# A two-layer decoder trunk with routed experts: where returned rows are added in the last expert round, and which banks sum its result

### Which function is being tuned?

```python
def swiglu(h, w_gate, w_up, w_down):
    return (jax.nn.silu(h @ w_gate) * (h @ w_up)) @ w_down

def moe_swiglu(h, w_router, w_gate, w_up, w_down):
    ...
    top_v, top_e = lax.top_k(logits, TOP_K)
    gates = jax.nn.softmax(top_v, axis=-1)
    ...
    yb = lax.map(expert_block, (buf.reshape(nblk, MOE_BLOCK, D), blk_e))
    y = yb.reshape(P, D)[dest] * g_sorted[:, None].astype(t.dtype)
    out = jax.ops.segment_sum(y, tok_sorted, num_segments=N)

def reference(...):
    ...
    x = x + moe_swiglu(rms_norm(x, g_ffn[layer]), w_router[j], w_gate_moe[j], w_up_moe[j], w_down_moe[j])
    return rms_norm(x, g_final)
```

### Which lines change?

The four additions of returned rows, and the wait for the gathers, move on VectorE from between the splits of the last round to behind its last split. The last round's down product is summed in banks 1 and 3 (the second banks of the gate and up columns) instead of 6 and 7; the instructions that open, read and free these banks follow.

```diff
+YLAST = (GATE + 1, UP + 1)
...
 # ScalarE
-            act.activation(y_hi[0], bank[YB][:].rearrange("p (c n) -> p c n", c=4), ACT.Copy).then_inc(yh_done, 1)
+            act.activation(y_hi[0], bank[YLAST[0]][:].rearrange("p (c n) -> p c n", c=4), ACT.Copy).then_inc(yh_done, 1)
...
 # VectorE
             for g in range(2, 7):
                 split_to(start + 2 * (g - 2) + 2 + SPL)
                 hidden_lo(g + 1)
-                if g == 2:
-                    dve.wait_ge(y_back, 16 * 2 * TT)
-                if g < 6:
-                    r, t = (g - 2) // 2, g % 2
+            split_to(start + DOWN)
+            dve.wait_ge(y_back, 16 * 2 * TT)
+            for r in range(2):
+                for t in range(TT):
                     link(dve.scalar_tensor_tensor(X[:, t, :], back[t][r], row_f[:, 3, t, r:r + 1], X[:, t, :],
                                                   ALU.mult, ALU.add))
-            split_to(start + DOWN)
             dve.wait_ge(last_done, TT + 1)
-            saw_product(YB, YB + 1)
-            for m in range(2):
+            saw_product(*YLAST)
+            for m, b in enumerate(YLAST):
                 dve.wait_ge(yh_done, m + 1)
-                dve.tensor_tensor(y_lo[m], bank[YB + m][:].rearrange("p (c n) -> p c n", c=4), y_hi[m].bitcast(F32),
-                                  ALU.subtract).then_inc(free[YB + m], 1)
+                dve.tensor_tensor(y_lo[m], bank[b][:].rearrange("p (c n) -> p c n", c=4), y_hi[m].bitcast(F32),
+                                  ALU.subtract).then_inc(free[b], 1)
...
 # TensorE
             expert_transposes(1, into=1)
-            open_bank(YB)
-            open_bank(YB + 1)
+            for b in YLAST:
+                open_bank(b)
             for j in range(DOWN - 1):
-                down_unit(j, into=1)
+                down_unit(j, into=1, to=YLAST)
                 if j % 2 and j // 2 + 2 < FB:
                     expert_transposes(j // 2 + 2, into=1)
             last_down_unit()
```

More of the change, by code:

```diff
@@ L1080, in _ @@
             act.wait_ge(y_half, 1)
-            act.activation(y_hi[0], bank[YB][:].rearrange("p (c n) -> p c n", c=4), ACT.Copy).then_inc(yh_done, 1)
+            act.activation(y_hi[0], bank[YLAST[0]][:].rearrange("p (c n) -> p c n", c=4), ACT.Copy).then_inc(yh_done, 1)
             act.wait_ge(unit_done, unit_at(start + DOWN))
-            act.activation(y_hi[1], bank[YB + 1][:].rearrange("p (c n) -> p c n", c=4), ACT.Copy).then_inc(yh_done, 1)
-            saw_product(YB, YB + 1)
+            act.activation(y_hi[1], bank[YLAST[1]][:].rearrange("p (c n) -> p c n", c=4), ACT.Copy).then_inc(yh_done, 1)
+            saw_product(*YLAST)
             def part_square(t, m):
@@ L2020, in down_units, with down_unit @@
                     last.then_inc(unit_done, 1)
-            def down_unit(j, small=False, into=0):
+            def down_unit(j, small=False, into=0, to=(YB, YB + 1)):
                 g, u = j // 2, j % 2
@@ L2036, in down_unit @@
                         if small:
-                            last = pair(bank[YB + m][:], h_hi[:, hp, hs], w_hi[:, s, ws], w_lo[:, s, ws], first, fin)
+                            last = pair(bank[to[m]][:], h_hi[:, hp, hs], w_hi[:, s, ws], w_lo[:, s, ws], first, fin)
                         else:
-                            last = triple(bank[YB + m][:], h_hi[:, hp, hs], h_lo[:, hp, hs], w_hi[:, s, ws],
+                            last = triple(bank[to[m]][:], h_hi[:, hp, hs], h_lo[:, hp, hs], w_hi[:, s, ws],
                                           w_lo[:, s, ws], first, fin)
@@ L2051, in last_down_unit @@
                         ws = slice(c * D + m * BLK, c * D + (m + 1) * BLK)
-                        last = triple(bank[YB + m][:], h_hi[:, 1, hs], h_lo[:, 1, hs],
+                        last = triple(bank[YLAST[m]][:], h_hi[:, 1, hs], h_lo[:, 1, hs],
                                       w_hi[:, s, ws], w_lo[:, s, ws], False, c == 1)
@@ L2379, in _ @@
                               y_hi[m], start=True, stop=False)
-                drained(YB + m)
+                drained(YLAST[m])
                 for t in range(TT):
```

### What does the profiler show before the change?

One profiled execution on the slowest core, in us unless ns is written; L12 is line 12 of the kernel. 1 busy time (PEld: TensorE's weight loads), 2 busy tenths in 40 slices (PEclk: granted clock), 3 DMA queues, 4 the chain that ended last, 5 costly groups with the idle time before them and its releaser, 6 DMA issues.

```text
span 1453.5 us, 19359 instructions
## 1 busy us (share of the span) xinstructions
PE 1403.7 (97%) x6739; PEld 1155.7 (80%) x6739; DVE 1207.9 (83%) x1504; ACT 1001.9 (69%) x1280; POOL 122.4 (8%) x185
## 2 busy tenths in 40 slices
PE   8999999999999999999999999999999999999967
PEld 6768888888988888888888788888888778787745
DVE  7776554544887689999999999999999989998947
ACT  7556444444632577888888877888888878887835
POOL 1000400000243065000000000000000000000010
PEclk9999999999999999999999999999999999999979
DMA  9515797554543459999999999999999999999971
GB/s 335 188 59 172 276 412 275 185 180 156 175 145 117 159 195 394 391 413 407 395 413 407 413 393 407 402 395 409 410 396 409 409 388 412 408 414 404 409 267 75
DMA packets 135743, 460.33 MB, mean 317 GB/s; under 512 B 9192, under 2 KB 18464, under 8 KB 121312
## 3 DMA queue, kind: packets, MB, share of 16 engines
q1 hardware_dynamic: 126752, 433.09, 77.7%
q0 software_dynamic: 7168, 25.43, 4.8%
q10 hardware_dynamic: 1728, 0.59, 0.2%
HBM read 438.37 MB, written 20.71 MB: 316 GB/s over the span
## 4 chain that ended last, share of the span: by engine, by line
PE 67%; DVE 13%; DMA 7%; issue 4%; ACT 3%; POOL 0%; DVEq 0%; ACTq 0%; SPq 0%; POOLq 0%
PE bank L1795 19%; PE bank L1797 19%; PE bank L1796 19%; DVE w_lo L1161 5%; DVE w_lo L1156 5%; DMA raw<-in_w_up_moe_dram 3%; DMA raw<-in_w_gate_moe_dram 2%; PE bank L1801 2%; PE bank L1802 2%; PE bank L2000 1%; ACT w_hi L742 1%; PE bank L2175 1%; DMA raw<-in_w_down_moe_dram 1%; ACT w_hi L747 1%; DVE t_hi L1658 1%
## 5 line engine op out<-in xcount | busy, mean ns | idle before, releaser
L742 ACT ACTIVATE w_hi<-raw 128x1024 fp32r<-128x1024 f32 x411 | 436.3, 1062 | 374.3 <-PE bank L1797 329.0
L1156 DVE TENSOR_TENSOR w_lo<-raw,w_hi 128x1024 fp32r<-128x1024 f32 x411 | 503.3, 1225 | 152.7 <-ACT w_hi L742 150.1
L1161 DVE TENSOR_TENSOR w_lo<-raw,w_hi 128x1024 fp32r<-128x1024 f32 x411 | 504.4, 1227 | 0.6 <-ACT w_hi L747 0.6
L1795 PE MATMUL bank<-w_hi,t_hi 128*128 128x512 f32 (+1 forms) x1088 | 430.5, 396 | 3.4 <-DVE w_lo L1156 2.0
L747 ACT ACTIVATE w_hi<-raw 128x1024 fp32r<-128x1024 f32 x411 | 430.4, 1047 | 0.8 <-DMA raw<-in_w_in_attn_dram 0.8
L1796 PE MATMUL bank<-w_lo,t_hi 128*128 128x512 f32 (+1 forms) x1088 | 421.7, 388 | 0.0
L1797 PE MATMUL bank<-w_hi,t_hi 128*128 128x512 f32 x672 | 262.3, 390 | 0.0
L1795 PEld LDWEIGHTS bank<-w_hi,t_hi 128*128 128x128 f32 x1088 | 204.9, 188 | 46.2 <-issue 3.7
L1796 PEld LDWEIGHTS bank<-w_lo,t_hi 128*128 128x128 f32 x1088 | 204.7, 188 | 40.8 <-issue 1.0
L1795 PE MATMUL bank<-w_hi,h_hi 128*128 128x512 f32 x408 | 165.2, 405 | 20.5 <-DVE w_lo L1156 13.8
L1797 PE MATMUL bank<-w_hi,t_lo 128*128 128x512 f32 (+1 forms) x472 | 182.4, 386 | 0.0
(11 more groups left out here) (345 smaller groups left out, 1342.5 us busy)
## 6 DMA issues: line engine op xcount, KB each, us to landing
raw<-in_w_gate_moe_dram SPq DMA_DIRECT2D x112, 1024.0 KB, 12.6
raw<-in_w_up_moe_dram SPq DMA_DIRECT2D x112, 1024.0 KB, 12.4
raw<-in_w_down_moe_dram SPq DMA_DIRECT2D x112, 1024.0 KB, 12.6
raw<-in_w_in_rec_dram SPq DMA_DIRECT2D x16, 1024.0 KB, 5.7
raw<-in_w_gate_dense_dram SPq DMA_DIRECT2D x14, 1024.0 KB, 5.2
raw<-in_w_up_dense_dram SPq DMA_DIRECT2D x14, 1024.0 KB, 5.3
raw<-in_w_down_dense_dram SPq DMA_DIRECT2D x14, 1024.0 KB, 5.0
raw<-in_w_in_attn_dram SPq DMA_DIRECT2D x8, 1024.0 KB, 14.8
```

The lines of the kernel that those rows point to most:

```text
L742: act.activation(w_hi[:, (u - 1) % SPL, half], raw[:, r, half], ACT.Copy).then_inc(hi_half, 1)
L1156: dve.tensor_tensor(w_lo[:, s, half], raw[:, r, half], w_hi[:, s, half].bitcast(F32), ALU.subtract).then_inc(lo_half, 1)
L1161: dve.tensor_tensor(w_lo[:, s, half], raw[:, r, half], w_hi[:, s, half].bitcast(F32), ALU.subtract).then_inc(lo_done, 1)
L1795: pe.matmul(o, lh, rh, start=start, stop=False)
```

### What were the times without the change?

| what | value |
|---|---|
| time, median of 3 runs | 1455.68 us (1454.31 to 1455.74) |
| profiled execution: its own time, its span | 1454.98 us, 1453.5 us |
| TensorE matmul busy | 1403.7 us, 97% |
| VectorE busy | 1207.9 us, 83% |
| ScalarE busy | 1001.9 us, 69% |
| one half split on VectorE (L1156, L1161) | 1225 and 1227 ns, 411 of each |
| one half split on ScalarE (L742, L747) | 1062 and 1047 ns, 411 of each |
| load of a down unit, issue to landing (median) | 12.6 us |

### Did it help?

Change in run time: -1.3%.

| what | before | after |
|---|---|---|
| time, median | 1455.52 us (4 runs) | 1436.62 us (1435.89 to 1437.37, 4 runs) |
| ratio of after to before | | 0.9872, 95% interval 0.9855 to 0.9889 |
| span of the profiled execution | 1453.5 us | 1434.3 us |
| TensorE matmul busy | 1403.7 us | 1400.6 us |

The kernel is 18.9 us faster. TensorE does the same 6739 matmuls, so what went is waiting, and with it matmuls at a lower clock. These are the lines after that answer to the earlier trace rows and the neighbouring copy-out, from the timeline of the changed kernel (start us, us, engine, line, operation, tiles, idle before and its releaser).

A forecast was written before the change was run, and what follows sets the result against it. TensorE was taken to set the last round's end. The product ends 20 us sooner, less 0.8 us coming back, giving 19.2 us saved and 1436.5 us, range 1434.5 to 1440.5.

The forecast's parts named there:

- The main cause, VectorE's wait for gathered rows in the middle of its splits: Last round: VectorE stands 11.22 us before gathered rows, splitting nothing, so TensorE idles 8.80 us; moving the additions removes this.
- The stop at the round's start: Last round's start: TensorE idles 5.55 us until VectorE has copied bank 7 out; using banks 1 and 3 removes this.
- Start at 1381.4 us and seven pairs of down units at 5.97 us: Last round's down product: seven undisturbed pairs, one without transposes, take 41.2 us, ending at 1422.6 instead of 1442.65, 20 us sooner.
- VectorE needs less than TensorE for a pair without an addition: Last round's splits: VectorE needs 5.6 us for a pair against TensorE's 5.97, so TensorE sets the pace.
- What comes back at the end: After VectorE's last split: four additions take about 5.6 us and delay the last result's split, costing 0.5 to 1 us.
- The gathered rows come later, but in time: Gathers of the last round: earlier weight loads may delay them a few us past 1410.67; VectorE asks near 1418, no wait.
- The way to a slower kernel that the prediction named: Gathers lose DMA engines to earlier loads, landing 30 us later at 1441: 1460 us in time; chance of slower 0.02.

### Why was the prediction right?

What made the kernel faster is that TensorE no longer stops twice in the last round's down product. Before, it stood 5.55 us until bank 7 was copied out, and 8.80 us because VectorE, which splits the weights for it, stood before gathered rows; behind the two stops lay 2.9 and 1.9 us of matmuls at the lower clock. Measured from the same VectorE instruction just ahead of the round, the product ends 20.3 us sooner, and 0.46 us come back in the tail.

The measured time, 1436.62 us against 1455.52 before, stands 0.1 us from the 1436.5 predicted. That it is so near is partly luck. By the trace the two effects come to 20.3 - 0.46 = 19.8 us, where the prediction had 19.2; the difference is about what the part ahead of the round, where nothing was changed, took longer in the profiled execution, 0.62 us. The four runs themselves lie 1.5 us apart. Point by point:

- **The main cause, VectorE's wait for gathered rows in the middle of its splits: right, and shown.** The prediction said that the additions hold up the splits because they wait for rows from DRAM. VectorE stood 11.22 us before the rows of earlier rounds, split nothing, and TensorE ran dry for 8.80 us. Moving the additions alone behind the last split gave 1443.37 us, ratio 0.9920 (0.9900 to 0.9939). Putting additions of the same size back between the splits, but of rows that need no gather, gave 1437.53 us and made the product only 1.8 us longer than in the changed kernel. It was the wait, not the work. The Trainium skill, "Perfetto Trace Analysis", section "Tensor Engine Instruction (MATMUL, LD_WEIGHTS)", says that VectorE's queue is strictly first in, first out; the trace agrees, as no split passed the waiting addition in those 11.22 us.
- **The stop at the round's start, 5.55 us, goes with the banks: right, but only in company.** The prediction named this stop and the wait for the rows side by side and did not say what removing either would bring without the other. With only the banks changed the kernel took 1455.54 us, ratio 1.0011 (1.0001 to 1.0021): the round began 5 us sooner and then waited 17.19 us instead of 8.80 for rows that came at 1411.12 us instead of 1410.67. With the additions out of the way the banks shorten the product by 7.71 us. The predicted sum held only because both parts of the change were made.
- **Start at 1381.4 us and seven pairs of down units at 5.97 us, 41.2 us in all, so a product that ends 20 us sooner: right, with two small errors against each other.** It began at 1382.16 and ended at 1422.99 instead of 1442.65, 20.3 us sooner once both are measured from the same VectorE instruction. The start came 0.83 us behind that instruction's and not 0.68; the pairs took 40.83 us, as two of them, and not one, had no transposes ahead of them within the sum. In this sum lies a term that the prediction did not name: behind each stop TensorE ran slow. Using the undisturbed pace for all pairs took it in. It is 2.9 us behind the first stop and 1.9 behind the second; in the kernel with the additions moved and the banks left, filling the first stop with matmuls on resident data made the product 2.47 us shorter, though the stop ended no sooner.
- **VectorE needs less than TensorE for a pair without an addition: right, with too high a figure.** The prediction added durations to 5.6 us. In the changed kernel the starts of VectorE's neighbouring splits of the hidden part, 1387.07 and 1392.20 us, one pair apart, give 5.13: neighbouring VectorE instructions overlap by about 0.1 us each in the trace. VectorE had more slack than was counted.
- **What comes back at the end, 0.5 to 1 us for the additions behind the last split: right in kind, a little too high.** VectorE's last split ended 4.5 us ahead of the product, where 5 were expected; the additions took 5.24 us, not 5.6, and the split of the last result began 0.69 us behind the first one-hot product instead of 0.46 ahead. The tail, from that product to the end of the span, grew by 0.46 us, from 10.85 to 11.31; in the kernel without additions behind the last split it was 10.84.
- **The gathered rows come later, but in time: right.** The last gather was issued by 1408.98 us instead of 1404.02, with the second store's landing awaited for 6.84 us instead of 3.19. That goes with weight loads that come sooner, as the prediction had it: this wait was 3.40 us with the additions alone moved, 5.17 us when in that kernel the first stop was filled with matmuls, and 6.13 us with the banks alone changed. The DMA engines carried 1 GB/s between 1413 and 1418 us, so the transfers were over some 5 us before VectorE asked at 1418.40, and it did not wait. The way to a slower kernel that the prediction named, rows that land only at 1441 us, was 28 us off.

These are the rows of the gathers in the changed kernel's timeline, and the stage that shows the DMA engines quiet:

```profile
1402.06 0.19 POOL L676 TENSOR_TENSOR row_f<-row_f,rt 128x2 f32<-128x2 f32 x1 [6.84 <-DMA done<-work]
...
1407.82 1.16 POOL L680 DMA_INDIRECT work<-done,row_from  x1 [0.30 <-issue]
```

```profile
1413.00:1418.00 5.00, 5.00 (x23) 4.13 (x22) 4.73 (x5) 4.24 (x5) 0.00 (x0) 1.00 0.00 1
```

### What carries over to other kernels?

A wait that stands in the program order of an engine that feeds another one costs the time that the fed engine runs dry, and the slow matmuls behind it. Put work that depends on the end of a long chain of DMAs behind the last instruction that feeds, even at the price of a few tenths of a microsecond at the end. Before counting two stops of one engine as two savings, ask whether the later one ends at a fixed date: here removing the earlier stop alone brought nothing, and removing the later one alone brought 11 to 12 us. Read an engine's pace from start to start, which here was 5.13 us where the durations added to 5.6, and take the pace of an undisturbed pair, so that the slow matmuls behind a stop are counted too.

### What did the runs show of the hardware?

- After TensorE had stood 5.55 us, 14 matmuls of 512 columns ran 0.43 us apart (0.59 from the first to the second) before the pace was 0.23 again; after 5.56 us in another run it was 12. The granted clock read 0.50 of full, 1.2 GHz, from 1387 to 1390 us, and 1.00 when the same wait was filled with 22 matmuls on resident data, which shortened the product by 2.47 us. The Trainium skill, "TensorE: Matmul & The Clock Gate", section "Wait — 56ns, not 53.3ns?", gives 426.7 ns from start to start at 1.2 GHz and 215.7 ns at 2.4 GHz for 512 columns. The trace agrees with the first (0.43 us); at full clock these float32r matmuls start 0.227 to 0.23 us apart, a little more than the page has, and the measurement decides.
- A run with one stop of 17.19 us came out 0.3 us from one with stops of 5.55 and 8.80 us: from the start of the same VectorE instruction ahead of the round to the first one-hot product it was 62.26 and 61.94 us.
- The VectorE instruction just ahead of the last round, from which the stretches were measured, started anywhere from 1380.38 to 1382.51 us in six executions whose code up to there does the same. That spread of 2.1 us is nearly as large as the clock effect of 2.47 us, which is why the effect was read from a mark within the trace.
